# Layer one: four of the eight modulation chunks formed on VectorE beside two projection chunks

## The diff under test

Chunks (1, 1), (1, 2), (1, 4) and (1, 5) are taken out of `MODS_BEHIND` and put into `MODS_BESIDE`. At projection chunks 2 and 5, before VectorE waits for the evictions of that chunk, it multiplies and adds two of them over eight blocks of 128 weights for both sides, 32 operations on 128x512. Their totals lie in tiles that post-processing uses later (`VX` and `E`), not in `acc`. TensorE makes the sums over partitions for both directly behind its projection chunk, and VectorE then adds the bias. In the ring the two chunks stand behind both halves of projection chunk 2 (or 5), ahead of the next one.

```diff
--- before.py
+++ after.py
@@ -62,8 +62,11 @@
 DILATION = ((128, 1), (512, 4), (2048, 16))
 
 
-MODS_BEHIND = ({0: (('ada', 0, 4), ('ada', 0, 5)), 1: (('ada', 1, 0),), 2: (('ada', 1, 1), ('ada', 1, 2)), 3: (('ada', 1, 3),), 4: (('ada', 1, 4), ('ada', 1, 5))},
+MODS_BEHIND = ({0: (('ada', 0, 4), ('ada', 0, 5)), 1: (('ada', 1, 0),), 3: (('ada', 1, 3),)},
                {0: (('ada2', 0, 3),), 1: (('ada2', 0, 4),), 2: (('ada2', 0, 5),), 3: (('ada2', 0, 6),), 4: (('ada2', 0, 7),), 5: (('ada2', 0, 8),), 6: (('ada2', 0, 9),)})
+
+
+MODS_BESIDE = {2: ((1, 1), (1, 2)), 5: ((1, 4), (1, 5))}
 
 MODS_DURING = ((0, 1, 2), (10, 11))
 
@@ -98,6 +101,8 @@
             chunk(kind, layer, c * 512, c * 512 + 512)
         if n + 1 < len(CHUNKS):
             items.append(("win", 0, *CHUNKS[n + 1], 1))
+            for layer, c in MODS_BESIDE.get(n + 1, ()):
+                chunk("ada", layer, c * 512, c * 512 + 512)
     for c in MODS_DURING[0]:
         chunk("ada2", 0, c * 512, c * 512 + 512)
     for n in range(2):
@@ -192,7 +197,8 @@
         pt_at = nc.sbuf_base
         PTf = sb("PT", 2 * 768)
         PT = PTf.rearrange("p (a n) -> p a n", a=2)
-        VX = sb("VX", 16 * 65).rearrange("p (t h n) -> p t h n", t=4, h=4)
+        VXf = sb("VX", 16 * 65)
+        VX = VXf.rearrange("p (t h n) -> p t h n", t=4, h=4)
         VWf = sb("VW", 8 * 65)
         VW = VWf.rearrange("p (d h n) -> p d h n", d=2, h=4)
         ST = sb("ST", 4 * 65)
@@ -317,6 +323,10 @@
         units_at = {}
         for n, it in enumerate(flat):
             kind = it[0]
+            if kind == "ada" and any((it[1], it[2] // 512) in z for z in MODS_BESIDE.values()):
+                dve_items += 1
+                released.append(("dve_freed", dve_items))
+                continue
             if kind == "ada":
                 ada_items += 1
                 released.append(("ada_used", ada_items))
@@ -364,6 +374,10 @@
         def ada_index(l, ch):
 
             return ADA_ORDER.index((l, ch))
+
+        def dve_rows(n):
+
+            return (VXf, Ef)[n % 2][:, 0:1024].rearrange("p (s n) -> p s n", s=2) if n <= 4 else acc[:, n % 2]
 
         def ada_rows_at(a):
 
@@ -1873,7 +1887,7 @@
 
             def ada_ops(kind, l, ch):
 
-                b_ = c.up("ada_dve") % 2
+                total = dve_rows(c.up("ada_dve"))
                 sides = ((0, 0), (1, 8)) if kind == "ada" else ((0, 16),)
                 for half in range(2):
                     n = index[(kind, l, ch * 512, ch * 512 + 512, half)]
@@ -1882,7 +1896,7 @@
                     for kk in range(4):
                         k = half * 4 + kk
                         for s, col in sides:
-                            o, sc = acc[:, b_, s, :], silu_c[:, col + k:col + k + 1]
+                            o, sc = total[:, s, :], silu_c[:, col + k:col + k + 1]
                             if k == 0:
                                 ins = v.tensor_scalar(o, w[:, kk, :], sc, None, ALU.mult)
                             else:
@@ -2227,9 +2241,15 @@
                     before = [[it[1:] for it in MODS_BEHIND[0].get(k - n, ())] if l == 0 else [] for n in (1, 2)]
                     for it in before[0]:
                         ada_copy(*it)
+                    beside = MODS_BESIDE.get(k, ()) if l == 0 else ()
+                    for it in beside:
+                        for _ in ada_ops("ada", *it):
+                            pass
                     dve.wait_ge(S("evict"), c.up("evict", units))
                     if before[1]:
-                        ada_sums(3 + k, before[1])
+                        ada_sums(4 + c.up("later_sums"), before[1])
+                    for i, it in enumerate(beside):
+                        columns_of("ada", *it, bank(4 + 2 * i, 0, 8))
                     if k == 6 and l == 0:
                         mods("ada", 1)
                         to("d2p", v.memset(gtmp[:, 0:1], 0.0))
@@ -2446,7 +2466,7 @@
                 to = bank(6 + a % 2, 0, 8) if to is None else to
                 for s in range(sides):
                     for j in range(4):
-                        ins = mm(to[:, 4 * s + j:4 * s + j + 1], acc[:, n % 2, s, 128 * j:128 * j + 128],
+                        ins = mm(to[:, 4 * s + j:4 * s + j + 1], dve_rows(n)[:, s, 128 * j:128 * j + 128],
                                  ones[:, 0:1], start=True, stop=True)
                 ins.then_inc(S("ada_cols"), 1)
 
@@ -2733,7 +2753,9 @@
                         if r:
                             unit(lambda b: project(b, t, its, r[0] - lo, r[1] - lo, hi - lo))
                     if l == 0:
-                        if k > 1:
+                        for i, _ in enumerate(MODS_BESIDE.get(k, ())):
+                            ada(2, bank(4 + 2 * i, 0, 8))
+                        if k - 2 in MODS_BEHIND[0]:
                             ada_row_cols([it[1:] for it in MODS_BEHIND[0][k - 2]])
                         for it in MODS_BEHIND[0].get(k, ()):
                             ada_rows(*it[1:])
```

## The computation

```python
silu_c, silu_cc = jax.nn.silu(c), jax.nn.silu(c_ctx)
for l in range(DEPTH):                        # DEPTH = 2
    mod_lat = silu_c  @ w_ada[l] + b_ada[l]   # [1024] x [1024, 3072]
    mod_ctx = silu_cc @ w_ada[l] + b_ada[l]
    x, ctx = _layer(x, ctx, mod_lat, mod_ctx, ...)   # _layer starts with (x normed * (1 + sc) + sh) @ w_in[l]
```

## Where the time went without the edit

| quantity | value |
|---|---|
| median of 3 runs | 1752.1 us (1742.13 to 1755.81) |
| profiled execution | 1752.57 us, span in the trace 1750.7 us |
| mean granted TensorE clock | 0.912 |
| busy share of the span: TensorE, VectorE, ScalarE, GpSimd | 90%, 57%, 39%, 10% |

### One profiled run, no edit

How to read it: one execution, slowest core, us unless ns; L and a number is a source line. 1 busy time by engine, 2 the same in 40 slices (tenths; PEclk the granted TensorE clock), 3 DMA queues, 4 the chain that set the end, 5 groups by cost and what they waited for, 6 DMA issues and landing times.

```text
span 1750.7 us, 19030 instructions
## 1 busy us (share of the span) xinstructions
PE 1569.7 (90%) x7325; PEld 1150.8 (66%) x7325; DVE 1006.4 (57%) x1575; ACT 680.8 (39%) x1083; POOL 172.2 (10%) x194
## 2 busy tenths in 40 slices
PE   5998967989999687999989999879999898979998
PEld 2776842754655353787768877557887676557886
DVE  2358165532385653765567745448777463257776
ACT  3302137112212423553126611136555565235663
POOL 1657520000000101000210001000000000000000
PEclk8999998679899778998989978989999898989999
DMA  9655402002376223774666634039887250058892
GB/s 341 241 164 202 169 24 97 26 1 96 133 251 225 91 81 105 219 255 154 154 162 232 222 121 132 25 104 309 301 301 260 96 168 2 1 180 301 293 303 101
DMA packets 186471, 290.70 MB, mean 166 GB/s; under 512 B 13739, under 2 KB 95115, under 8 KB 186380
## 3 DMA queue, kind: packets, MB, share of 16 engines
q1 hardware_dynamic: 171936, 272.93, 45.8%
q0 software_dynamic: 13200, 13.03, 3.4%
q10 hardware_dynamic: 1244, 3.52, 0.6%
HBM read 287.96 MB, written 1.49 MB: 165 GB/s over the span
## 4 chain that ended last, share of the span: by engine, by line
PE 73%; DVE 18%; ACT 6%; issue 2%; DMA 1%; DVEq 0%; SPq 0%; ACTq 0%
PE ps L1126 31%; PE ps L2525 13%; DVE P L1847 3%; PE ps L2433 3%; PE ps L2543 2%; PE ps L2544 2%; PE ps L2545 2%; DVE acc L1889 2%; PE ps L1309 2%; PE ps L1290 2%; DVE small L2101 2%; DVE E L1847 1%; DVE acc L1006 1%; PE ps L1298 1%; ACT ps L1739 1%
## 5 line engine op out<-in xcount | busy, mean ns | idle before, releaser
L1126 PE MATMUL ps<-WB,YP 128*128 128x512 f32 x1152 | 278.8, 402 | 8.1 <-DVE WB L1847 4.7
L1126 PEld LDWEIGHTS ps<-WB,YP 128*128 128x128 f32 x1152 | 219.3, 192 | 58.4 <-issue 3.8
L1847 DVE TENSOR_TENSOR WP<-ring,WP 128x2048 fp32r<-128x2048 f32 x96 | 218.8, 2290 | 50.1 <-ACT WP L693 50.0
L1126 PE MATMUL ps<-WP,XP 128*128 128x512 f32 x960 | 233.2, 396 | 9.5 <-DVE WP L1847 9.5
L1126 PEld LDWEIGHTS ps<-WP,XP 128*128 128x128 f32 x960 | 178.8, 189 | 47.2 <-DVE WP L1847 10.6
L693 ACT ACTIVATE WP<-ring 128x2048 fp32r<-128x2048 f32 x96 | 183.3, 1914 | 38.2 <-PE ps L1126 38.2
L1847 DVE TENSOR_TENSOR WB<-ring,WB 128x512 fp32r<-128x512 f32 x192 | 127.8, 690 | 93.2 <-ACT WB L610 91.4
L2525 PE MATMUL ps<-ring,XT 128*128 128x512 f32 (+3 forms) x448 | 166.9, 529 | 5.4 <-ACT XT L1656 3.3
L610 ACT ACTIVATE WB<-ring 128x512 fp32r<-128x512 f32 x192 | 113.7, 628 | 63.9 <-PE ps L1126 63.9
L2525 PEld LDWEIGHTS ps<-ring,XT 128*128 128x128 f32 x448 | 87.3, 205 | 77.0 <-issue 66.2
L1889 DVE SCALAR_TENSOR_TENSOR acc<-ring,silu_c,acc 128x512 f32<-128x512 f32 x168 | 126.0, 750 | 4.5
(11 more groups left out here) (346 smaller groups left out, 2249.9 us busy)
## 6 DMA issues: line engine op xcount, KB each, us to landing
ring<-in_w_ada SPq DMA_DIRECT2D x72, 1024.0 KB, 7.6
ring<-in_a_w_in SPq DMA_DIRECT2D x36, 1024.0 KB, 5.1
ring<-in_w_gate SPq DMA_DIRECT2D x64, 512.0 KB, 4.7
ring<-in_w_up SPq DMA_DIRECT2D x64, 512.0 KB, 5.7
ring<-in_w_down SPq DMA_DIRECT2D x32, 1024.0 KB, 7.0
ring<-in_w_in SPq DMA_DIRECT2D x24, 1024.0 KB, 8.8
ring<-in_b_w_in SPq DMA_DIRECT2D x12, 1024.0 KB, 5.1
ring<-in_w_out SPq DMA_DIRECT2D x8, 1024.0 KB, 5.1
```

What stands on the lines that cost most here:

```text
L1126: ins = mm(dst, x(a), w(b), start=(start and n == 0), stop=(stop_ and n == 2))
L1847: return v.tensor_tensor(out_, a, b, op)
```

## On the chip

The edit cost 1.8% of the run time.

| | before | after |
|---|---|---|
| median, us | 1753.95 (1742.13 to 1757.43, 4 runs) | 1785.66 (1778.37 to 1790.99, 4 runs) |
| ratio | 1 | 1.0182, 95% interval 1.0139 to 1.0224 |
| profiled execution, us | 1752.57 | 1781.11 |
| span in the trace, us | 1750.7 | 1779.2 |
| VectorE busy, us | 1006.4 | 1063.4 |

The kernel became 31.7 us slower by the medians. VectorE has 57.0 us more busy time, more than the 48 us that 64 operations of 0.75 us would make, although four copies of 0.7 us are gone.

What follows compares the result with a forecast made beforehand. It took the chain of waits through VectorE as the bound: 14 us lost at chunk 2, 5 to 8 us at chunk 5, less 1.7 us behind chunk 6, in all 17 to 20 us; forecast 1770.5 us, between 1757 and 1783.

Steps and rivals of the forecast that it cites:

- The chain through post-processing: From 107 to 172 us waits run through VectorE; whatever delays the start of chunk 2's post-processing delays chunk 5.
- two copies saved: Between chunk 2's post-processing and chunk 5, two copies of 0.7 us go away, taking 1.4 us off the 15 us delay.
- The weights of the second chunk come late: Beside projection chunk 2, halves issued at 101.75 us, the first landed at 106 or 107; VectorE ends at about 118.5.
- The other case: Beside chunk 2, weights land early, VectorE finishes by 108 us; 7 us of row products and load waits saved, about 1746 us.
- 0.75 us for one operation: Beside chunks 2 and 5, VectorE's 32 added operations take about 0.75 us each, 24 us ahead of each wait.
- its bounds of 5 and 8 us for the loss behind chunk 5: VectorE ends at 199 us, 4 us behind the projection, sums follow: 5 to 8 us, more if GpSimd's splitting slows VectorE.
- The sums at 1.7 us for 16 matmuls: Behind chunk 2, TensorE adds 1.7 us of sums, then another 1.7 for older chunks; post-processing starts near 122.5 us.
- the 1.7 us that were to come back behind it: Behind chunk 6, the sums saved there give back 1.7 us.
- TensorE done with chunk 2 at 105 us: TensorE finishes projection chunk 2 at 105 us, then waits for VectorE's two halves, which end at about 118.5.
- The sum: Over the whole kernel, the losses at chunks 2 and 5 less the gain behind chunk 6 make 17 to 20 us.

## Looking back

### Why the prediction was wrong

It forecast 1770.5 us, between 1757 and 1783, slower by 17 to 20 us; 1785.66 us was measured, slower by 31.7. The direction and the chain were right; two terms of the sum were too small, a gain did not come, and one wait was not thought of. Positions below are counted from VectorE's last copy ahead of the change, which stands at 83.50 us before and at 85.64 after; the loss inside the first layer is read where the scale of the second layer is formed, behind chunk 6.

The main cause of the outcome: slowed by GpSimd's splitting of the weights, VectorE takes 32 to 33 us for each pair of chunks, where it had been idle for 20 to 23 us, and TensorE waits for it before it can form the sums and go on. Behind chunk 5 this is shown by itself: with that pair alone on VectorE the kernel took 1768.41 us, 1.0122 times as long (1.0063 to 1.0182; 18.4 us inside the first layer), with no load waited for, and with half of the multiplications left out of the full change TensorE's wait there went from 9.35 us to nothing. Beside chunk 2 it shares the place with late weights: with that pair alone on VectorE the kernel took 1773.52 us. It is not the whole of the loss: with half of the multiplications left out 22.4 of the 38.6 us inside the first layer remained, and 16.1 with the small loads moved back as well, so that the weights were issued earlier. In those two runs TensorE's longer sums and its wait for the weights of chunk 3, both below, are still there.

- *The chain through post-processing.* The prediction said that whatever delays the post-processing of chunk 2 delays chunk 5 by as much, less 1.4 us for two copies saved. Right: the start came 22.5 us later, chunk 5 20.7 us.
- *The weights of the second chunk come late.* The prediction put their first half at 106 or 107 us and so VectorE's work on them at the same time; in the trace after, which lies 2.14 us later, that is 108 to 109. It began at 108.75. Right. The other case, that VectorE is done by 108 us because the weights land early, did not come about: even with the small loads moved back, so that these weights were issued earlier, VectorE ended at 121.70 us.
- *0.75 us for one operation.* The prediction gave each pair 32 operations of 0.75 us, 24 us. This step failed. The figure came from a later stretch in which GpSimd is idle, and the text put the slowing by GpSimd at no more than the 3 us between its bounds of 5 and 8 us for the loss behind chunk 5. The rows of one line in the kernel after, sorted by tile (ns min/median/max), show both prices:

```profile
L1903 DVE SCALAR_TENSOR_TENSOR acc<-ring,silu_c,acc x168: 741/752/753, 315.0 to 1140.8; 128x512 f32<-128x512 f32 x168
L1903 DVE SCALAR_TENSOR_TENSOR E<-ring,silu_c,E x28: 750/872/1661, 91.3 to 213.8; 128x512 f32<-128x512 f32 x28
```

  The 168 later operations, all behind GpSimd's last subtraction at 252.0 us, lie between 741 and 753 ns; those beside the projections reach 1661. Windows of the same kernel in which VectorE does nothing else tell when: with GpSimd idle the nine operations that fall into one, the outer ones cut at its edges, take 6.92 us, with GpSimd busy nine take 10.96 us (columns: window, length, PE, PEld, DVE, ACT and POOL busy, granted clock, DMA share, GB/s).

```profile
98.60:106.00 7.40, 6.14 (x28) 4.75 (x26) 6.92 (x9) 0.00 (x0) 0.36 (x1) 1.00 0.31 63
```

```profile
114.00:125.30 11.30, 7.46 (x29) 6.21 (x29) 10.96 (x9) 3.67 (x5) 10.45 (x8) 0.62 0.17 48
```

  ScalarE is busy too in the second window, so the run that takes work from GpSimd and from no other engine decides: with most of its subtraction taken out for chunks 5 and 6, the 32 operations beside chunk 5 took 26.2 us in place of 33.3. So the term of 24 us measured 33.3, and beside chunk 2 the two halves of the second chunk, 12 us in the prediction, measured 16.5. On the path this is 9 us behind chunk 5 (7.2 of which the cut of the subtraction gave back) and 4.6 us beside chunk 2, where VectorE ended 39.6 us after its copy in place of the 35.0 forecast. The Trainium skill, "SBUF — State Buffer", section "Who interferes with whom", says that a VectorE instruction with two SBUF inputs contends with a GpSimd instruction that reads SBUF. The trace agrees: the multiply-add reads the weights and its total, and goes from 0.75 to as much as 1.66 us beside GpSimd's subtraction, which itself goes from 1.29 to 1.73 us.
- *The sums at 1.7 us for 16 matmuls.* The prediction allowed 1.7 us for the new sums of the second chunk and as much for those of the older chunks. This step failed as well. Before the change such a group had taken 1.84 us:

```profile
105.16 1.84 PE L2474 MATMUL ps<-K,acc 128*128 128x2 f32 x16
```

  After it, groups of 16 took up to 3.58 us, where the granted clock was 0.50, the lower of TensorE's two levels, 1.2 GHz. Beside chunk 2 the bias came 6.5 us after VectorE's last operation (125.24 to 131.78) in place of the 4 us forecast. Windows after the change, around the wait behind chunk 5 (same columns):

```profile
220.00:231.00 11.00, 1.82 (x17) 1.74 (x15) 10.61 (x12) 1.98 (x3) 4.27 (x3) 0.73 0.91 325
231.00:242.00 11.00, 10.83 (x37) 9.58 (x38) 3.66 (x16) 1.06 (x1) 0.08 (x1) 0.50 0.42 152
242.00:262.00 20.00, 19.05 (x84) 15.43 (x82) 0.17 (x2) 2.39 (x4) 8.59 (x9) 1.00 0.16 52
```

  TensorE had been idle for most of 11 us; then it ran for 11 us at 0.50, and only after that at 1.00. The Trainium skill, "TensorE: Matmul & The Clock Gate", section "HAM oscillation — how this bites in real kernels", describes such a restart at the lower level after a gap; the trace agrees with 0.50. Chunk 6 began at that level, and the 1.7 us that were to come back behind it turned into a further loss of 1.3 us (38.6 against 37.3). The wait is not the only thing that the lower clock followed. With half of the multiplications left out, the clock beside chunk 2 fell while TensorE did nothing but these sums, without a gap between them:

```profile
120.00:121.80 1.80, 1.80 (x18) 1.76 (x17) 0.00 (x0) 1.69 (x3) 1.51 (x2) 1.00 0.30 23
123.00:128.50 5.50, 5.50 (x27) 5.50 (x27) 0.00 (x0) 0.00 (x0) 0.00 (x0) 0.50 1.05 398
```

  Behind chunk 5 of that run, too, TensorE waited for nothing and had 1.00 through the sums, yet chunk 6 ran at 0.50 from 222 to 224 us, and the 1.7 us did not come back (24.1 us from the bias behind chunk 5 to the second layer's scale, 23.9 before the change). Why the clock fell there is open.
- *What was not thought of.* The prediction had TensorE done with chunk 2 at 105 us, free to wait for VectorE alone. But the weights of chunk 3, which had been loaded early, are late behind the pair, and GpSimd, which takes the first block of chunk 3 ahead of finishing the last of chunk 2, held TensorE for 11.92 us inside chunk 2. This hardly shows in the time, because VectorE ended at 125.24 us while TensorE, in spite of that wait, was ready at 124.12 (125.30 less the 1.18 us it waited). With the weights issued earlier (1787.44 us) the post-processing of chunk 2 began 2.3 us earlier than with the change, with half of the multiplications left out (1773.56 us) 2.7 us, with both (1753.99 us) 10.0 us: VectorE's work and the late weights are two limits, and each hides the other.
- *The sum.* Forecast 17 to 20 us; the loss inside the first layer is 38.6 us, and the medians lose 31.7 us (1.39% to 2.24%). That the median lies only 2.7 us above the range does not speak for the sum. In the pair of profiles, 10 us came back from 317 us on (357 after), behind everything that was changed, where the same instructions ran in 42 us at a granted clock of 0.53 before and in 32 us at 0.82 after. The profiles of the six experiments show either case, three each. Whether the change makes the better case likelier, or the two profiles fell so by chance, is open.

### What to carry to other kernels

The idle time of an engine is a place for work only if the work ends inside it at the price it has there: an elementwise operation's price is read from a stretch in which the neighbour that competes with it is as busy as in the stretch it is moved to. Before a load is put ahead of others, look for the first reader of what is pushed back, and for program order on an engine that prepares data one step ahead, since it stops the step before as well. And a wait of TensorE can be charged twice, as behind chunk 5 here: once as idle time (9.35 us), once as the work that follows it at the lower clock (11 us at 0.50).

### What was not expected of the hardware

VectorE's multiply-add on 128x512 in f32, 0.75 us alone, took 1.04 us in the mean of the 28 beside chunk 5 (29.2 us by 28), and single ones 1.66 us, while GpSimd's subtraction of the same size went from 1.29 to 1.73 us: both engines lost by running together. And a stretch of the same instructions, unchanged by any of the kernels, took 42 us in four of eight profiles and 31 or 32 us in the other four, at granted clocks of 0.52 to 0.54 and 0.82 to 0.94.
